# Reordering VectorE and ScalarE work in the tile scan of a gated DeltaNet block, and one weight split

**Profiler page.** The page is one execution under the profiler, slowest core; times in us unless marked ns, Lnnn a source line. Parts: engine busy times, 40 slices in busy tenths (PEclk is TensorE's granted clock), DMA queues, the critical chain, the costliest instruction groups (busy, mean ns, idle before and its releaser), DMA issues.

```text
span 2551.1 us, 36233 instructions
## 1 busy us (share of the span) xinstructions
PE 2481.2 (97%) x12446; PEld 2036.7 (80%) x12446; DVE 1437.6 (56%) x2184; ACT 1002.8 (39%) x1821; POOL 147.0 (6%) x165
## 2 busy tenths in 40 slices
PE   5999999999999999999999999999999999999998
PEld 4788788888878778888887877888888787788886
DVE  6676563354667656345466765524556675552544
ACT  4466322222456632222345563212234655321222
POOL 0022000000002200000000210000000021000000
PEclk9999999999999999999999999999999999999999
DMA  4210222224221122223322112222332211222231
GB/s 152 99 50 18 99 99 98 92 99 151 106 90 51 43 83 99 99 91 132 117 107 83 42 51 91 98 98 93 136 121 98 75 42 59 91 99 91 98 140 74
DMA packets 62019, 233.16 MB, mean 91 GB/s; under 512 B 7232, under 2 KB 7232, under 8 KB 61248
## 3 DMA queue, kind: packets, MB, share of 16 engines
q1 hardware_dynamic: 55728, 202.64, 22.2%
q0 software_dynamic: 6160, 28.84, 3.1%
HBM read 223.06 MB, written 8.39 MB: 91 GB/s over the span
## 4 chain that ended last, share of the span: by engine, by line
PE 79%; issue 8%; DVE 7%; ACT 5%; POOL 2%; DMA 0%; ACTq 0%; DVEq 0%; POOLq 0%; SPq 0%
PE ps L1278 78%; POOL pp L370 1%; ACT w_h L424 1%; PE ps L1425 1%; ACT xi L546 1%; ACT dt L530 1%; DVE tmp L1028 1%; POOL xi L391 1%; DVE w_l L772 0%; DVE sm L914 0%; DVE acc L780 0%; DVE gb L977 0%; DMA stage<-w 0%; DVE at L912 0%; DVE d L906 0%
## 5 line engine op out<-in xcount | busy, mean ns | idle before, releaser
L1278 PE MATMUL ps<-h_h,w_h 128*128 128x512 f32 x2016 | 797.6, 396 | 18.8 <-DVE h_l L1217 8.7
L1278 PE MATMUL ps<-h_h,w_l 128*128 128x512 f32 x2016 | 787.3, 391 | 0.0
L1278 PE MATMUL ps<-h_l,w_h 128*128 128x512 f32 x2016 | 787.0, 390 | 0.0
L772 DVE TENSOR_TENSOR w_l<-stage,w_h 128x1024 fp32r<-128x1024 f32 (+1 forms) x385 | 469.9, 1221 | 283.4 <-ACT w_h L424 270.0
L424 ACT CAST w_h<-stage 128x1024 fp32r<-128x1024 f32 (+1 forms) x385 | 399.7, 1038 | 570.9 <-PE ps L1278 562.0
L1278 PEld LDWEIGHTS ps<-h_h,w_h 128*128 128x128 f32 x2016 | 379.9, 188 | 112.1 <-issue 15.4
L1278 PEld LDWEIGHTS ps<-h_l,w_h 128*128 128x128 f32 x2016 | 380.4, 189 | 79.9 <-issue 2.9
L1278 PEld LDWEIGHTS ps<-h_h,w_l 128*128 128x128 f32 x2016 | 379.9, 188 | 79.9
L1278 PE MATMUL ps<-ff_h,w_h 128*128 128x512 f32 x1024 | 400.0, 391 | 0.0
L1278 PE MATMUL ps<-ff_h,w_l 128*128 128x512 f32 x1024 | 398.4, 389 | 0.0
L1278 PE MATMUL ps<-ff_l,w_h 128*128 128x512 f32 x1024 | 398.4, 389 | 0.0
(11 more groups left out here) (198 smaller groups left out, 2117.7 us busy)
## 6 DMA issues: line engine op xcount, KB each, us to landing
stage<-w SPq DMA_DIRECT2D x385, 512.0 KB, 3.2
x_next<-x POOLq DMA_DIRECT2D x20, 512.0 KB, 6.4
xs<-x POOLq DMA_DIRECT2D x4, 2048.0 KB, 7.9
out<-xs POOLq DMA_DIRECT2D x32, 256.0 KB, 2.3
bia<-bias POOLq DMA_DIRECT2D x1, 1536.0 KB, 7.4
cst<-con SPq DMA_DIRECT2D x1, 704.0 KB, 4.6
prm<-par SPq DMA_DIRECT2D x1, 39.5 KB, 1.7
```

What stands on the lines that cost most here:

```text
L772: dve.tensor_tensor(w_l[:, b, 0:k], stage[:, s, 0:k], w_h[:, b, 0:k].bitcast(F32), ALU.subtract).then_inc(w_lo.sem, 1)
L1278: return pe.matmul(o, a, b, start=start, stop=stop)
```

**Starting point.**

- time, median of 3 runs: 2554.27 us (2552.64 to 2554.54)
- the profiled execution: 2552.64 us, span 2551.1 us
- TensorE matmul busy: 2481.2 us, 97% of the span
- VectorE busy: 1437.6 us, 56%
- ScalarE busy: 1002.8 us, 39%
- granted TensorE clock: 0.997 of full speed
- TensorE waiting for VectorE's `out_square` (L1142): 6.9 us, 8 times
- TensorE waiting for `norm_square` (L850): 4.0 us, 4 times
- TensorE waiting for `mix_lo` (L1157): 0.9 us, 4 times

**Reference program.**

```python
def step(state, inp):
    qk_i, q_dec_i, k_dec_i, u_i, w_i, gl_i = inp
    v_new = u_i - jnp.einsum('bhcd,bhde->bhce', w_i, state)
    o = (jnp.einsum('bhcd,bhde->bhce', q_dec_i, state)
         + jnp.einsum('bhcs,bhse->bhce', qk_i, v_new))
    state = state * gl_i[..., None, None] + jnp.einsum('bhcd,bhce->bhde', k_dec_i, v_new)
    return state, o
...
o_gdn = (o_gdn * lax.rsqrt(jnp.mean(o_gdn * o_gdn, axis=-1, keepdims=True) + EPS)
         * gdn_norm_w[l].astype(f32) * jax.nn.silu(z))
...
mix = jnp.concatenate([o_gdn, o_attn.astype(x.dtype)], axis=-1)
x = x + mix @ w_out[l]
```

**Patch.** In the scan, VectorE gates the output of tile t-1 ahead of the state update of tile t instead of behind it, for every tile but the first. `attend(18)` keeps its place behind `new_state` (for t = 3, 12 + 2t is 18) but stands behind `gated(2)` now. ScalarE copies the mix of tile t-1 right behind its root, ahead of the attention step and the square of tile t. In the query units, VectorE splits the weights of a unit ahead of the square for the query norm instead of behind it.

```diff
@@ ScalarE, tile scan
                     attend(11 + 2 * t)
                     if t:
                         out_root(t - 1)
+                        mix_hi(t - 1)
                     if t == TILES - 1:
                         attend(18)
                     out_square(t)
                     if t < TILES - 1:
                         attend(12 + 2 * t)
-                    if t:
-                        mix_hi(t - 1)
                 out_root(TILES - 1)
                 mix_hi(TILES - 1)
@@ VectorE, query units
                 for j in range(PAIRS):
                     t = j
+                    split_lo(g, CONV, U_AQ + 2 + j - CONV)
                     norm_square(j + 1)
-                    split_lo(g, CONV, U_AQ + 2 + j - CONV)
@@ VectorE, tile scan
                 for t in range(TILES):
                     attend(11 + 2 * t)
-                    new_state(t)
-                    if t == TILES - 1:
-                        attend(18)
                     if t:
                         gated(t - 1)
-                    if t < TILES - 1:
-                        attend(12 + 2 * t)
+                    new_state(t)
+                    attend(12 + 2 * t)
                     out_square(t)
                     if t:
                         mix_lo(t - 1)
```

**Forecast.** TensorE, busy 97% of the span, was taken as the bound, so added waits count directly. Scan delays of 5.1 us a group, 20.6 us in four, and nothing for the weight split gave 2575 us, range 2566 to 2582.

**Effect.** Slower: a run takes 1.2% more time than it did.

The changed kernel takes 2583.8 us (median of 4, 2581.31 to 2585.77) against 2553.54 us before (median of 4): a ratio of 1.0117, 95% interval 1.0103 to 1.0132, or 30.3 us slower. The range of the prediction ended at 2582. The profiled execution has a span of 2582.5 us, 31.4 us above that of before, with the same 36233 instructions.

The account below looks back on a forecast made before the run.

Parts of the forecast that it names:

- step 1: Tile scan: state update behind root and gating ends near 872.2 instead of 868.5, square sum 1.1 us later; costs 1.1 us.
- step 2: Tile scan: state ready near 883.75, last tile's values start then, mean slips from 882.49 to about 885.8; 3.3 us in all.
- step 3: Tile scan's end: low half ends near 893.4, output projection 5.4 us late; some 0.3 us absorbed, 5.1 us a group.
- a state ready at 883.75: Scan, step 2: gating starts at 880.08 + 1.1, state ready 2.55 us later; 1.8 us of TensorE values start then.
- with slack before TensorE asks: Query units: split ahead of norm square delays VectorE's decay work about 0.65 us a pair; counted nothing, at most 2.6 us.

**Why the prediction had the direction and the scan's mechanism right and the size too small.**

The prediction was 2575 us, 20.7 above the 2554.27 us from which it started, with 2582 as its upper end. The changed kernel takes 2583.8 us, 30.3 us slower than the kernel before.

**The main cause was foreseen.** VectorE runs its list in order. The state update of tile t, which TensorE needs for the next tile, had run right after its input and now stands behind the gating of tile t-1, which waits for ScalarE's root. With VectorE's order in the scan changed and nothing else, the kernel took 2574.56 us against 2553.37: 21.2 of the 30.3 us, some of it through a lowered clock. TensorE then waits 13.4 us for the state, where it had not waited at all. The Trainium skill, "PSUM — Partial Sum Buffer", section "Engine vs sequencer instructions", calls the queues of ScalarE and VectorE strict FIFO; the trace agrees: VectorE sat idle for 2.2 us with the state update's input ready.

**The size of the scan's part was right at full clock.** A step is one tile of the scan. The prediction gave 1.1 us for step 1, 2.2 for step 2, and 1.8 net for step 3, 5.1 us a group. With only the scan changed, and the clock full throughout its four scans, the trace has 1.03, 2.11 and 1.65 us, 4.8 us a group, 19.2 us in four, and the kernel took 2571.01 us, 18.0 us slower. One sum in it was off: a state ready at 883.75 and 1.8 us of products give 885.6, not 885.8, so step 2 was 2.0 and the group 4.9 us, a little nearer to what was measured.

**The step that failed: the weight split was priced at nothing.** In each query unit the change puts VectorE's weight split ahead of its norm square. The prediction said that VectorE's decay work came 0.65 us later "with slack before TensorE asks", and at most 2.6 us (the square on which the 0.65 rests lasts 0.69 in its row). It did not price the norm square itself, for which TensorE waits. With the split moved alone the kernel took 2558.51 us against 2553.37, 5.1 us slower; its trace shows 1.25 us in each group at the last of the five norm sums (one for the keys, four for the queries) and 0.4 us at a weight unit behind it, 6.6 us in four groups. Two things were wrong. The moved split has to wait for ScalarE's rounding, which comes only after the copy of the query columns: in the last query unit of a group the square started 0.03 us after that copy had ended and now starts 2.25 us after it. The copy itself comes 1.1 us later, as ScalarE's packing ahead of it waits for VectorE's delayed products. The square was so pushed back by 3.3 us. And the four squares of the queries don't have the same slack. Each of the first three is asked for 9.4 us after the norm sum ahead of it (9.75 for the first), with tile products and a whole unit between (769.12 to 778.52 in the kernel before); the last is asked for 3.9 us after (778.52 to 782.44), with tile products alone between. Its square had been ready at 780.34, 2.1 us early; 3.3 less 2.1 is the 1.2 us of the trace.

**The term that was missing: the clock.** The prediction took every TensorE duration at the full clock. The split alone would have left it inside its range: 2575 with 5.1 to 6.6 us more is 2580 to 2582. The clock carried it past the upper end. The profiled execution of the changed kernel has five short stretches at half the clock in its scans, each beginning within 1.5 us behind one of the new waits; the kernel before had none there, though its trace shows three elsewhere, behind waits of 2.1 us. At 894.1 to 897.3 us 15 products went through where 26 do at full clock. Across the four scans TensorE fell 25.7 us further behind the kernel before in that execution, and 19.2 us in one with the same waits and a full clock, so the clock made some 6 us of this span. It is not certain in any one execution: with only the scan changed the times ran from 2569.8 us, at a mean granted clock of 0.998, to 2578.9, at 0.995, and three of five executions had 0.998. All eight executions of the changed kernel had 0.994 to 0.996. Why it lost the clock each time and the kernel with the scan alone mostly not, no run shows. With products of constants put into the waits, so that TensorE had work there, the traced scans kept the full clock and the kernel took 2577.58 us against 2583.8. The Trainium skill, "TensorE: Matmul & The Clock Gate", section "What's actually happening", has it that the throttled state is the default and that activity releases it; the order of events here, wait first and halved clock right behind, agrees.

**The sum.** In the traces, split 6.6 us and scan at full clock 19.2 us make 25.8 us; by the times of the two kernels that change one part each it is 5.1 and 18.0, or 23.1 us. What is left of the 30.3 us, 4.5 to 7.2 us, I put down to the clock, and the two traced executions bear it out. Ahead of the last 40 us the changed kernel has six stretches at half the clock, five in its scans and one behind them, and the kernel before has three. By the granted clock each loses some 1.7 us, so three more are about 5 us, an estimate; the spans, 31.4 us apart, leave 5.6 us beside the 25.8.

**What didn't add up simply.** With the state update put first again and the rest of the scan as changed, the kernel was still 12.7 us slower. The late low half of the attention output alone is 1.7 us (its interval touches none), so the rest comes with ScalarE's early mix copy, which waits for VectorE's gating and holds the squares and casts behind it. Yet with the state update late, adding the early copy lengthened the wait ahead of the output projection only from 6.7 to 7.6 us: it runs beside the state update, 1.20 us of ScalarE against 1.11 us of VectorE. Each of the two hides the other there, and undoing one alone gives little back at that place. The early copy was not run alone: with VectorE's old order it would wait for a gating that itself waits for a cast behind the copy.

**What to carry to other kernels.**

On an engine that runs in order, put the result that the busiest engine waits for ahead of work that itself waits for a third engine: here 1.11 us of state update, held by 2.2 us of idle time and 1.4 us of gating, cost 18 to 21 us in twelve steps. Look for the tightest instance of a repeated pattern, mostly the last, before calling a delay absorbed: of four squares that look alike three were asked for 9.4 us or more after the sum ahead of them, the last 3.9 us after. And when a change opens waits of one to two microseconds on TensorE, look in the trace of before for what followed its own waits of that length, and widen the upper end of the forecast, since the clock may fall behind them.

**What the runs showed of the hardware that was not expected.**

Waits of TensorE of 1.4 to 1.9 us were followed by stretches at a granted clock of 0.50 in the traced execution of the changed kernel, five in four scans, but by none in the scans of a traced execution with the scan's change alone and the same waits. The kernel before shows the same irregularity: of its four waits of 2.1 us for the MLP's low halves three were followed by half clock and one, at 935.9 us, was not. Two kernels with the new waits spread over 8 and 9 us in time and the changed kernel over 4.5, while 15 runs of the kernel before spread over 4.7 us; within the first two the time followed the mean granted clock.
